# One-hot rows: both numbers compared in one VectorE operation, the gate multiplied in by ScalarE

## What was changed

VectorE writes both one-hot matrices of four tokens with one comparison, ones and zeros only. ScalarE then multiplies the gate into the `i1` rows in place, one activation with a per-partition scale for each token, two groups ahead of the one whose product it copies out. TensorE waits for ScalarE's rows rather than VectorE's.

```diff
+GATE_AHEAD = 2
...
-    oh_2 = gb.tile("oh_2", [P, OH_T, P], F32)
-    oh_1 = gb.tile("oh_1", [P, OH_T, P], F32)
+    oh = gb.tile("oh", [P, OH_G, 2, GRP, P], F32)
...
+            def gate_group(body, g):
+
+                act.wait_ge(oh_ready, TN // GRP * l + GROUPS * body + g + 1)
+                for k in range(GRP):
+                    row = oh[:, g % OH_G, 0, k]
+                    last = nc.scalar.activation(row, row, ACT.Copy, scale=g_t[:, ds(BODY_T * body + GRP * g + k, 1)])
+                last.then_inc(oh_gated, 1)
...
                     for g in range(b * GROUPS // (2 * pairs), (b + 1) * GROUPS // (2 * pairs)):
+                        gate_group(body, g + GATE_AHEAD)
                         keep_gates(sw, q, body, g)
...
+            for g in range(GATE_AHEAD):
+                gate_group(0, g)
             for w in range(WIN):
...
             for g in range(GROUPS):
+                if g + GATE_AHEAD < GROUPS:
+                    gate_group(WIN * BODIES - 1, g + GATE_AHEAD)
                 act.wait_ge(g_tok, TN // GRP * (l + 1) - GROUPS + g + 1 + OH_G)
...
-            steps_n = iota_ps.unsqueeze(1).to_broadcast([P, GRP, P])
+            steps_n = iota_ps.unsqueeze(1).unsqueeze(1).to_broadcast([P, 2, GRP, P])
...
-                    nc.vector.tensor_tensor(oh_2[:, GRP * r:GRP * (r + 1)], steps_n,
-                                            i_t[:, 1, ds(t0, GRP)].unsqueeze(2).to_broadcast([P, GRP, P]), ALU.is_equal)
-                    for k in range(GRP):
-                        last = nc.vector.tensor_scalar(oh_1[:, GRP * r + k], iota_ps, i_t[:, 0, ds(t0 + k, 1)],
-                                                       g_t[:, ds(t0 + k, 1)], ALU.is_equal, ALU.mult)
-                    last.then_inc(oh_ready, 1)
+                    nc.vector.tensor_tensor(oh[:, r], steps_n,
+                                            i_t[:, :, ds(t0, GRP)].unsqueeze(3).to_broadcast([P, 2, GRP, P]),
+                                            ALU.is_equal).then_inc(oh_ready, 1)
...
                 pe.wait_ge(g_ev, TN // GRP * l + GROUPS * body + g + 1)
-                pe.wait_ge(oh_ready, TN // GRP * l + GROUPS * body + g + 1)
+                pe.wait_ge(oh_gated, TN // GRP * l + GROUPS * body + g + 1)
                 for k in range(GRP):
-                    last = nc.tensor.matmul(ps[:, 2 + g % RING, k * P:(k + 1) * P], oh_2[:, GRP * (g % OH_G) + k],
-                                            oh_1[:, GRP * (g % OH_G) + k], start=True, stop=True)
+                    last = nc.tensor.matmul(ps[:, 2 + g % RING, k * P:(k + 1) * P], oh[:, g % OH_G, 1, k],
+                                            oh[:, g % OH_G, 0, k], start=True, stop=True)
```

More of the change, by code:

```diff
@@ L365, in build @@
         "gate_sub", "gate_exp", "gate_ready", "sel_tr", "sel_act"))
-    oh_ready, g_tok, g_ev = sem("oh_ready"), sem("g_tok"), sem("g_ev")
+    oh_ready, oh_gated, g_tok, g_ev = sem("oh_ready"), sem("oh_gated"), sem("g_tok"), sem("g_ev")
     idx_u_set, idx_v_set = sem("idx_u_set"), sem("idx_v_set")
```

## What the kernel has to compute

```python
experts = i1 * PEER_N_KEYS + i2
gates = jax.nn.softmax(cand_s, axis=-1)
ue = jnp.take(u, experts, axis=0)
ve = jnp.take(v, experts, axis=0)
act = jax.nn.gelu(jnp.einsum('chkd,cd->chk', ue, xc), approximate=False)
return jnp.einsum('chk,chkd->cd', gates.astype(xc.dtype) * act, ve)
```

## Baseline

| | |
|---|---|
| time, median of 3 runs | 3270.34 us (3270.07 to 3271.58) |
| time of the profiled execution | 3272.12 us |
| its span | 3270.3 us |
| PE busy | 3173.4 us (97%) |
| DVE busy | 2537.1 us (78%) |
| POOL busy | 1958.6 us (60%) |
| ACT busy | 1306.9 us (40%) |
| granted clock of TensorE, mean | 0.992 |

### Profiler output for the unedited kernel

The page is one execution under the profiler, slowest core; times in us unless marked ns, Lnnn a source line. Parts: engine busy times, 40 slices in busy tenths (PEclk is TensorE's granted clock), DMA queues, the critical chain, the costliest instruction groups (busy, mean ns, idle before and its releaser), DMA issues. The chain is left out here.

```text
span 3270.3 us, 64230 instructions
## 1 busy us (share of the span) xinstructions
PE 3173.4 (97%) x18582; PEld 2886.0 (88%) x18582; DVE 2537.1 (78%) x5431; ACT 1306.9 (40%) x2080; POOL 1958.6 (60%) x1556
## 2 busy tenths in 40 slices
PE   8998999999999999999999999999999999999997
PEld 8878889999999888888798787999999998888886
DVE  1475658888888899999925746588888888999998
ACT  2464234444444333333324643344444443333332
POOL 3454348888654466666545543488885535666665
PEclk9999999999999999999999999999999999999999
DMA  4002139999787699999820021499997867999996
GB/s 162 36 2 78 54 107 321 319 320 319 244 297 252 245 338 337 339 335 335 281 103 26 2 78 61 131 320 319 321 319 243 290 241 276 338 338 337 337 333 225
DMA packets 249405, 765.22 MB, mean 234 GB/s; under 512 B 28384, under 2 KB 95712, under 8 KB 241376
## 3 DMA queue, kind: packets, MB, share of 16 engines
q1 hardware_dynamic: 170400, 459.95, 42.6%
q0 software_dynamic: 73728, 268.47, 22.0%
q10 hardware_dynamic: 5184, 35.65, 3.1%
HBM read 677.98 MB, written 85.98 MB: 234 GB/s over the span
## 5 line engine op out<-in xcount | busy, mean ns | idle before, releaser
L705 POOL TENSOR_TENSOR st_lo<-st_raw,st_hi 128x1024 fp32r<-128x1024 f32 x290 | 698.1, 2407 | 463.2 <-ACT st_hi L979 457.4
L979 ACT CAST st_hi<-st_raw 128x1024 fp32r<-128x1024 f32 x544 | 569.9, 1048 | 662.9 <-PE ps L2096 638.0
L2005 PE MATMUL ps<-t_hi,st_hi 128*128 128x384 f32 (+1 forms) x2288 | 794.4, 347 | 0.0
L2006 PE MATMUL ps<-t_lo,st_hi 128*128 128x384 f32 (+1 forms) x2288 | 786.2, 344 | 0.0
L813 POOL TENSOR_TENSOR wt_lo<-w_f,wt_hi 128x384 fp32r<-128x384 f32 x256 | 417.9, 1633 | 319.5 <-ACT wt_hi L1110 319.4
L2009 PE MATMUL ps<-t_hi,st_lo 128*128 128x384 f32 (+1 forms) x2288 | 462.6, 344 | 0.0
L2005 PEld LDWEIGHTS ps<-t_hi,st_hi 128*128 128x128 f32 x2288 | 430.0, 188 | 10.2
L2006 PEld LDWEIGHTS ps<-t_lo,st_hi 128*128 128x128 f32 x2288 | 430.1, 188 | 10.0
L2009 PEld LDWEIGHTS ps<-t_hi,st_lo 128*128 128x128 f32 x2288 | 408.5, 188 | 10.9
L1022 ACT ACTIVATE h_out<-ps 128x384 f32<-128x384 f32 x256 | 125.9, 492 | 695.4 <-PE ps L2009 614.5
L2096 PE MATMUL ps<-st_hi,wt_hi 128*128 128x512 f32 x1536 | 390.6, 390 | 2.7 <-ACT wt_hi L1110 2.7
(11 more groups left out here) (222 smaller groups left out, 4969.1 us busy)
## 6 DMA issues: line engine op xcount, KB each, us to landing
st_raw<-in_peer_u SPq DMA_DIRECT2D x256, 512.0 KB
st_raw<-in_peer_v SPq DMA_DIRECT2D x256, 512.0 KB
gelu_d<-h_out SPq DMA_DIRECT2D x256, 192.0 KB
h_in<-gelu_d SPq DMA_DIRECT2D x256, 192.0 KB
gates_d<-g_stage ACTq DMA_DIRECT2D x32, 1024.0 KB
g_ch<-gates_d SPq DMA_DIRECT2D x56, 512.0 KB, 6.1
w_raw<-in_w_in SPq DMA_DIRECT2D x16, 1168.0 KB, 5.3
st_raw<-in_peer_w_q SPq DMA_DIRECT2D x32, 512.0 KB
```

Of the source, the lines that this page charges most:

```text
L705: nc.gpsimd.tensor_tensor(st_lo[:, s].rearrange("p c f -> p (c f)"), st_raw[:, r], st_hi[:, s].rearrange("p c f -> p (c f)").bitcast(F32), ...
L979: nc.scalar.copy(st_hi[:, r % 2].rearrange("p c f -> p (c f)"), st_raw[:, r]).then_inc(st_h, 1)
L2005: nc.tensor.matmul(dst, st_hi[:, s, c], t_hi[:, c, rows], start=c == 0, stop=False)
L2006: nc.tensor.matmul(dst, st_hi[:, s, c], t_lo[:, c, rows], start=False, stop=False)
```

## Timing with the edit

The edit cost 1.3% of the run time.

The changed kernel takes 3311.68 us (median of 4, 3310.37 to 3315.45) against 3270.96 us (median of 4) on the same chip: ratio 1.0126, 95% interval 1.0109 to 1.0144. It is slower by 1.26%; the forecast was 0.8%, and the time lies just inside the upper edge of the range.

The account below looks back on a forecast made before the run. The prediction took TensorE as the limit where the change acts, with ScalarE's added work hidden except in three places: 18 us in bursts, 6 us at starts, 4 us in last bodies, together 28 us, giving 3297 us, range 3284 to 3312 us.

Parts of the forecast that it names:

- What bounds it: Stage of the change: TensorE limits, busy 199.37 of 200 us in bodies 0 to 7; VectorE's 140 us relief nearly all off path.
- fastest case: Strongest opposing case: ScalarE's operations overlap well, only TensorE's 1.2 us wait for VectorE's rows goes: 3268 us; within 0.2%: chance 0.06.
- Hidden in bodies 0 to 7: Bodies 0 to 7: a pair of groups needs 4.3 us of ScalarE in a period of about 6 us, so no loss.
- The price of one gate operation: ScalarE's 768 added operations: 0.21 to 0.3 us each, G = 0.95 us for a group.
- The bursts of bodies 8 to 10: Four groups in a row: third starts G later, fourth a further G + 0.55 - 0.97 us; 1.5 us, 12 times, 18 us.
- The starts: Start of each layer's one-hots: first two gate groups stand behind a gelu and a rounding; about 3 us, twice, 6 us.
- The last body: Last body turns from VectorE's pace to ScalarE's, G + 0.55 us for six groups: about 2 us, twice, 4 us.

## Afterwards

### Why the direction was right and the size was not

**Main cause.** The kernel became slower by about 40 us (3311.7 against 3271.0) because ScalarE's 768 gate multiplications stand in program order ahead of the copies that free TensorE's PSUM banks, and at the start of each layer's one-hot stage ahead of TensorE's first rows. With those operations left out, and the joined comparison kept, the kernel took 3267.4 us against 3271.3; with half of them it took 3284.7; with all of them 3311.7. With all of them, but each copy ahead of the gate multiplications, it took 3291.0. Below, a gate group is the four multiplications for one group of four tokens, G is the time by which it holds up what stands behind it on ScalarE, and a burst is the run of four groups that TensorE multiplies between two expert blocks (24 large matmuls each) in bodies 8 to 10, 12 bursts in the two layers.

**What bounds it: right.** The prediction said that TensorE is the limit in this stage and that VectorE's relief is off the path. VectorE's busy time fell by 140 us, and with that half of the change alone the gain was about 4 us (interval 0.02 to 0.21%), from the few places where TensorE had waited for VectorE's rows. Those waits were 2.4 us in the trace, four of 0.6; the 1.2 us that the prediction names for its fastest case are those of one layer, while its 3268 us fit the 2.4.

**Hidden in bodies 0 to 7: right.** A pair of groups followed by an expert block leaves ScalarE room. The eight bodies took 186.04 us before and 186.04 us after, although ScalarE's busy time there about doubled (82.65 to 158.18 us in 200).

**The price of one gate operation: wrong, and the larger part of the miss.** The prediction took it from a 128x128 gelu without a scale operand (313 ns alone, less 0.1 us of overlap: 0.21 us back to back), allowed up to 0.3, and settled on G = 0.95 us for a group of four. Measured: 396 ns alone, 0.295 us back to back, G = 1.18 us. With 1.18 in the place of 0.95 the prediction's own terms add up to about 36.5 us instead of 28. The difference is the scale: each operation reads one number per partition from SBUF. With a constant instead, the same operation took 303 ns alone and 0.20 us back to back, and the kernel 3296.0 us: 15.7 of the 40 us hang on this operand, some 3.4 us of half clock included. The trace of before had a hint: a copy of 128x512 out of PSUM took 582 ns and one that scaled by `sc_s` (line 907), and also rounded its output, 671 ns. The page "ScalarE: Activation LUTs" of the Trainium skill (What ACT_TABLE_LOAD costs) gives 186 ns + 0.833 ns an element with immediate scale and bias, some 93 ns more for each pointer operand, and 93 ns of overlap back to back; by that an estimate for 128 elements is 293 and 386 ns, and the traces agree (303 and 396 ns).

**The bursts of bodies 8 to 10: mechanism right, size off.** Each of 12 bursts was to lose G for the third group (its bank's copy comes a gate group later) and G + 0.55 - 0.97 us for the fourth (one more gate group and a copy of 0.55 us, less TensorE's own 0.97 us for a group): 1.5 us at G = 0.95, together 18 us. At full clock they lost 1.9 us each, as the formula gives for G = 1.18, and with the clock told next 25.9 us in all. With half the gate operations a burst lost 0.72 us, with the constant scale 1.14 us, with the copy first, where only the fourth group's term is left, 0.74 us: each within 0.13 us of what was expected from the same terms.

**What the sum put at nothing: the clock, about 6.7 us.** About 3.4 of those 25.9 us are three bursts in which TensorE, after waiting 2 us, ran at half its clock for a while: from gelu to gelu they took 11.77, 11.68 and 12.37 us where the one of the same shape at full clock took 10.81. Another 3.3 us are in the two starts: 2.78 us of wait, and then a granted clock of 0.53 and 0.50 in which 16 small matmuls took 3.65 and 3.58 us instead of 1.95. That this is the clock and not the wait shows in the kernel with half the gate operations: its two starts waited 2.20 and 2.19 us, the first ran on at full clock and lost 1.58 us, the second at half clock and lost 3.18.

**The starts: mechanism right, 7.5 us instead of 6.** The first gate groups stood behind a gelu and a rounding that need the expert block just ended. With the two groups moved ahead of them, the start took 10.69 us instead of 14.61 (10.85 before the change), and the kernel 3304.5 us. Of the 3.8 us lost in layer 0, 1.7 were the half clock behind the wait. What the wait alone cost was 2.1 us, less than the 3 us forecast: TensorE waited 2.8 us, but the 0.6 us that it had waited there for VectorE's rows are gone.

**The last body: 6.2 us instead of 4.** Eight groups without an expert block moved from VectorE's pace to ScalarE's, one gate group and one copy every 1.65 us; again the price of the gate group carries the difference. With the constant scale the last body lost 0.85 us in layer 0 instead of 3.08. Half clock fell in here too (24 small matmuls in 4.62 us), but ScalarE went on without a pause, so it cost nothing that the trace shows.

Summed: 28 us were forecast (3298 us if added to the 3270.3 before; the prediction says 3297), 39.6 us are found in these three places, and the stages outside them came out 1.3 us shorter. The dearer gate group (8.5 us by the prediction's terms) and the clock (6.7 us) together are more than the 11.6 us missed, because the starts without the clock, and the last bodies and bursts a little too, lost less than those terms give. In one launch the half clock fell into one burst of layer 0 and two of layer 1. Only one launch of each kernel was traced, so that it also makes the wider spread of the changed kernel's times (3310.4 to 3315.5 us) was not shown.

### What to carry to other kernels

An engine that is 40% busy is no free place for work if it also releases the buffers of the limiting engine: look for the stretch in which its releases come in a row, and put new work behind the release, not ahead of it. Price an operation by a row with the same kinds of operands; on ScalarE a scale per partition cost 93 ns per operation here, a third of a 128-column operation. Where TensorE is the limit, a new wait of 2 to 3 us can be paid a second time in clock: 0.9 to 1.7 us for each such stretch here, and not behind every wait.

### What the runs showed of the hardware

- ScalarE, 128x128 in SBUF, in place: 303 ns with a constant scale and 396 ns with a scale for each partition; back to back 0.20 and 0.295 us.
- TensorE's clock: after 2.78 us of idling the granted clock was 0.53 for the next 2 us, about the lower of its two levels (1.2 of 2.4 GHz). After 1.99 us of idling it fell to 0.57 in one burst and stayed at 1.00 in another of the same shape; in the kernel with half the gate operations it stayed at 1.00 after 2.20 us in layer 0 and fell to 0.51 after 2.19 us in layer 1; after waits of 1.37 us the bursts kept full speed. The page "TensorE: Matmul & The Clock Gate" of the Trainium skill (Part 1) names the same two levels and ties the lower one to an array that was not busy; the 2.78 us case agrees.
- One VectorE comparison of 128x1024 with a broadcast operand in PSUM took 1.22 us, against 1.96 us from the first start to the last end (1094.27 to 1096.23 in the trace of before) for the five smaller operations that it replaced.
